# A gated DeltaNet layer with the row term of its exponents as a bias of the exponential, and a new order of work

### What does this kernel compute?

```python
g = jnp.cumsum(g.reshape(b, h, n, c), axis=-1)          # c = 64 tokens of a chunk
diff = g[..., :, None] - g[..., None, :]
decay = jnp.where(incl, jnp.exp(jnp.where(incl, diff, 0.0)), 0.0)
a_mat = jnp.where(strict, jnp.einsum('bhnid,bhnjd->bhnij', kb, k) * decay, 0.0)
ia = a_mat + jnp.eye(c, dtype=a_mat.dtype)
u = lax.linalg.triangular_solve(ia, vb, left_side=True, lower=True, unit_diagonal=True)
...
qk = jnp.where(incl, jnp.einsum('bhnid,bhnjd->bhnij', q, k) * decay, 0.0)
...
def step(s, xs):
    q_c, k_c, u_c, w_c, qk_c, sd_c = xs
    v_new = u_c - jnp.einsum('bhck,bhkv->bhcv', w_c, s)
    o_c = jnp.einsum('bhck,bhkv->bhcv', q_c, s) + jnp.einsum('bhij,bhjv->bhiv', qk_c, v_new)
    s = s * sd_c[..., None, None] + jnp.einsum('bhck,bhcv->bhkv', k_c, v_new)
    return s, o_c
```

### What was edited?

The row term, in float32, is now the bias of ScalarE's exponential (`brow`). A bias is one value per partition and the two heads of a tile have two, so each tile takes two exponentials of 256 columns. The `onehot` products and their constants are gone, and `columns` splits 8 values per token where it split 12. All window loops run over `NW + 3` steps and have a new order. The core of the diff; the window loops are cut to parts of TensorE's and ScalarE's:

```diff
@@ -75,7 +75,7 @@
         E_l = gb_("E_l", [128, 7])
         mask = [None] + [gb_(f"mask{lv}", [128, 64], BF16) for lv in range(1, 7)]
         emask = gb_("emask", [128, 128], BF16)
-        onehot = [gb_(f"onehot{k}", [96, 512], BF16) for k in range(2)]
+        brow = [gb_(f"brow{k}", [128, 4, 4]) for k in range(2)]
         sel = gb_("sel", [96, 8, 128], BF16)
         sm = lambda n: gb_(n, [128, 16, 16])
         beta, cg, clb, nbeg, kd0, sdec = [sm(n) for n in ("beta", "cg", "clb", "nbeg", "kd0", "sdec")]
@@ -89,8 +89,8 @@
         cssx = gb_("cssx", [128, 4, 4])
         lnv = gb_("lnv", [128, 4, 4])
         rk = gb_("rk", [128, 4, 2])
-        stg = gb_("stg", [128, 4, 12])
-        stm = gb_("stm", [128, 4, 12])
+        stg = gb_("stg", [128, 4, 8])
+        stm = gb_("stm", [128, 4, 8])
         spl = gb_("spl", [128, 4, 96], BF16)
         epsq = [gb_(f"epsq{i}", [128, 4, 2]) for i in range(2)]
         nber = [gb_(f"nber{i}", [128, 4, 4]) for i in range(2)]
@@ -292,9 +292,8 @@
                 w, t0 = wof(n), loc(n, c)
                 freed(e, ("row", w))
                 R = rowsT[w % 2]
-                mm(pbank(b), R[:, t0:t0 + 128], onehot[kh][:], True, False)
                 mm(pbank(b).rearrange("p (a b) -> p a b", b=128), ident[:], emask[:].unsqueeze(1).to_broadcast([128, 4, 128]),
-                   False, False)
+                   True, False)
                 for k in range(4):
                     h, typ = 2 * kh + k // 2, k % 2
                     m = mm(psum[:, b, k * 128:(k + 1) * 128], sel[:, 4 * typ + h, :], R[:, t0:t0 + 128], False, k == 3)
...
@@ -428,93 +427,129 @@
             mm(psum[:, LM, 0:256], Tri, gr2).then_inc(S("cum_done"), 1)
             mm(psum[:, LM, 256:512], onesF, gr2).then_inc(S("cum_done"), 1)
             e.wait_ge(S("const_ready"), 1)
-            for s in range(NW + 2):
-                w0, w1, w2 = s, s - 1, s - 2
-                if 0 <= w2 < NW:
+            for s in range(NW + 3):
+                w0, w1, w2, w3 = s, s - 1, s - 2, s - 3
+                if 1 <= w1 < NW:
+                    c_half(8 * w1 + 7, 0)
+                    c_half(8 * w1 + 7, 1)
+                if 0 <= w2 < NW:
+                    q_lv(2 * w2 + 1, 3)
+                    x_lv(2 * w2 + 1, 3)
+                    vv(2 * w2, 1)
+                if 0 <= w1 < NW:
+                    rows(w1)
+                if 0 <= w2 < NW:
+                    ktr(2 * w2 + 1, 0)
+                    m_lv(2 * w2 + 1, 4)
+                if 0 <= w1 < NW:
+                    ee(2 * w1, 0, 0)
+                if 0 <= w2 < NW:
...
@@ -726,7 +719,11 @@
                         freed(e, ("kk", n - 1, 1))
                     else:
                         e.wait_ge(S("aq"), 2 * n)
-                act(ex[x % 2][:], gbank(("e", n, c, kh)), AF.Exp).then_inc(gfree(("e", n, c, kh)), 1)
+                for h in range(2):
+                    cols = slice(256 * h, 256 * h + 256)
+                    i = act(ex[x % 2][:, cols], gbank(("e", n, c, kh))[:, cols], AF.Exp,
+                            bias=brow[wof(n) % 2][:, cc_(n, c), 2 * kh + h:2 * kh + h + 1])
+                i.then_inc(gfree(("e", n, c, kh)), 1)
 
             def gexp(n, c):
                 x = 2 * n + c
@@ -824,125 +821,123 @@
             act(fl(sdec), c2, AF.Exp).then_inc(S("gc"), 1)
             e.wait_ge(S("glsub"), 1)
             act(fl(kd0), f2(gl), AF.Exp).then_inc(S("gc"), 1)
-            for s in range(NW + 2):
-                w0, w1, w2 = s, s - 1, s - 2
+            for s in range(NW + 3):
+                w0, w1, w2, w3 = s, s - 1, s - 2, s - 3
+                if 1 <= w1 < NW:
+                    tap3(8 * w1 + 7)
+                if 0 <= w3 < NW:
+                    ycopy(2 * w3 + 1, 1)
+                if 0 <= w2 < NW:
+                    x_up(2 * w2 + 1, 3)
+                    vcopy(2 * w2, 1)
+                if 0 <= w1 < NW:
+                    rows(w1)
+                if 0 <= w2 < NW:
+                    ktv_copy(2 * w2 + 1, 0)
+                    vscale(2 * w2 + 1, 0)
+                if 0 <= w1 < NW:
+                    eexp(2 * w1, 0, 0)
+                if 0 <= w2 < NW:
+                    gexp(2 * w2 + 1, 1)
+                if 0 <= w1 < NW:
+                    eexp(2 * w1, 0, 1)
+                if 0 <= w2 < NW:
+                    x_up(2 * w2 + 1, 4)
+                if 0 <= w1 < NW:
+                    eexp(2 * w1, 1, 0)
+                if 0 <= w2 < NW:
+                    ycopy(2 * w2, 0)
+                    osquare(2 * w2, 1)
+                    ktv_copy(2 * w2 + 1, 1)
+                if 0 <= w1 < NW:
+                    eexp(2 * w1, 1, 1)
+                if 0 <= w2 < NW:
+                    x_up(2 * w2 + 1, 5)
+                    scopy(2 * w2, 1)
+                    vscale(2 * w2 + 1, 1)
+                    zsilu(2 * w2 + 1, 0)
+                if 1 <= w0 < NW:
+                    tap3(8 * w0)
                 if 1 <= w1 < NW:
                     silu(8 * w1 + 5)
-                    tap3(8 * w1 + 7)
-                if 0 <= w2 < NW:
-                    osquare(2 * w2, 1)
+                if 0 <= w1 < NW:
+                    x_up(2 * w1, 0)
                 if 1 <= w1 < NW:
                     silu(8 * w1 + 6)
...
                     x_up(2 * w1 + 1, 1)
-                    vscale(2 * w1 + 1, 0)
-                if 1 <= w0 < NW:
-                    tap3(8 * w0 + 6)
+                    gexp(2 * w1, 1)
                 if 0 <= w0 < NW:
                     stats(w0)
                 if 0 <= w1 < NW:
+                    scopy(2 * w1, 0)
+                    x_up(2 * w1 + 1, 2)
+                    gexp(2 * w1 + 1, 0)
+                if 1 <= w0 < NW:
+                    tap3(8 * w0 + 6)
+                if 0 <= w1 < NW:
                     osquare(2 * w1, 0)
-                    x_up(2 * w1 + 1, 2)
-                if 1 <= w0 < NW:
-                    silu(8 * w0 + 4)
-                if 0 <= w1 < NW:
-                    zsilu(2 * w1, 1)
-                if 0 <= w2 < NW:
-                    ycopy(2 * w2 + 1, 1)
-                if 0 <= w1 < NW:
-                    scopy(2 * w1, 0)
-                    zsilu(2 * w1 + 1, 0)
-                if 0 <= w0 < NW:
-                    rows(w0)
-                if 0 <= w1 < NW:
-                    x_up(2 * w1 + 1, 3)
-                if 0 <= w0 < NW:
-                    eexp(2 * w0, 0, 0)
-                if 0 <= w1 < NW:
-                    gexp(2 * w1 + 1, 0)
-                    vcopy(2 * w1, 1)
-                if 0 <= w0 < NW:
-                    eexp(2 * w0, 0, 1)
-                if 0 <= w1 < NW:
-                    x_up(2 * w1 + 1, 4)
-                    ktv_copy(2 * w1 + 1, 1)
-                if 0 <= w0 < NW:
-                    eexp(2 * w0, 1, 0)
-                if 0 <= w1 < NW:
-                    vscale(2 * w1 + 1, 1)
-                    scopy(2 * w1, 1)
-                if 0 <= w0 < NW:
-                    eexp(2 * w0, 1, 1)
-                if 0 <= w1 < NW:
-                    gexp(2 * w1 + 1, 1)
-                    x_up(2 * w1 + 1, 5)
             phase_end(e, 1)
 
             def out_stats(l, t):
...
@@ -1393,6 +1384,7 @@
                     e.wait_ge(S("row_mm"), w)
                 if w > 1:
                     freed(e, ("ks", 2 * w - 3, 1))
+                    freed(e, ("kk", 2 * w - 3, 1))
                 done(ts(rk[:], cssx[:, :, 0:4:2], 1.0, EPS, ALU.mult, ALU.add))
                 nt()
                 done(e.tensor_tensor(out=rk[:], in0=rk[:], in1=mhalf[:, 0:8].rearrange("p (a b) -> p a b", b=2),
@@ -1402,15 +1394,16 @@
                 done(ts(lk, lk, -0.5, 0.0, ALU.mult, ALU.add))
                 nt()
                 s4 = lambda a, j: a[:, :, 4 * j:4 * j + 4].rearrange("p c (k h) -> p c k h", h=2)
-                e.tensor_tensor(out=s4(stg, 0), in0=kb(lk), in1=hk(cg), op=ALU.subtract)
-                e.tensor_tensor(out=s4(stg, 1), in0=hk(clb), in1=kb(lk), op=ALU.add)
-                done(e.tensor_copy(out=stg[:, :, 8:12], in_=hd(cg)))
+                done(e.tensor_tensor(out=brow[k][:].rearrange("p c (k h) -> p c k h", h=2), in0=kb(lk), in1=hk(cg),
+                                     op=ALU.subtract))
+                e.tensor_tensor(out=s4(stg, 0), in0=hk(clb), in1=kb(lk), op=ALU.add)
+                done(e.tensor_copy(out=stg[:, :, 4:8], in_=hd(cg)))
                 done(e.tensor_tensor(out=nber[k][:].rearrange("p c (k h) -> p c k h", h=2), in0=hk(nbeg), in1=kb(rk[:]),
                                      op=ALU.mult))
                 done(e.tensor_tensor(out=kdr[k][:].rearrange("p c (k h) -> p c k h", h=2), in0=hk(kd0), in1=kb(rk[:]),
                                      op=ALU.mult))
                 nt()
-                hi, mid, lo = spl[:, :, 0:12], spl[:, :, 32:44], spl[:, :, 64:76]
+                hi, mid, lo = spl[:, :, 0:8], spl[:, :, 32:40], spl[:, :, 64:72]
                 done(e.tensor_copy(out=hi, in_=stg[:]))
                 nt()
```

(191 more changed lines are left out.)

314 lines of the change are left out of this document (90 added, 224 removed).

### What does the profiler show before the change?

The page is one execution under the profiler, slowest core; times in us unless marked ns, Lnnn a source line. Parts: engine busy times, 40 slices in busy tenths (PEclk is TensorE's granted clock), DMA queues, the critical chain, the costliest instruction groups (busy, mean ns, idle before and its releaser), DMA issues.

```text
span 1722.8 us, 43502 instructions; the slowest of 8 cores (1715.5 to 1722.8 us)
## 1 busy us (share of the span) xinstructions
PE 1529.6 (89%) x13500; PEld 862.0 (50%) x13500; DVE 1051.3 (61%) x1657; ACT 1015.4 (59%) x2254; POOL 955.6 (55%) x1705
## 2 busy tenths in 40 slices
PE   1657999889998999899998869989999999999997
PEld 1335556556665566556655534444444444444443
DVE  1637788889888888788888635564443344434221
ACT  3647899899999999899999843441111111111211
POOL 6647777777777777877677532233334333333233
PEclk9869999999999999999999979999999999999999
DMA  8231210100000010200003334445441221211242
GB/s 198 87 50 17 36 27 2 20 9 2 2 2 2 2 27 10 32 14 3 2 3 51 51 75 135 125 129 114 74 74 30 45 45 30 49 25 25 86 150 107
DMA packets 33533, 84.75 MB, mean 49 GB/s; under 512 B 3872, under 2 KB 4128, under 8 KB 33312
## 3 DMA queue, kind: packets, MB, share of 16 engines
q0 software_dynamic: 20496, 37.82, 14.0%
q1 hardware_dynamic: 12816, 44.15, 8.0%
HBM read 103.00 MB, written 16.78 MB: 70 GB/s over the span
## 4 chain that ended last, share of the span: by engine, by line
PE 54%; issue 13%; ACT 10%; DVE 9%; POOL 9%; DMA 2%; POOLq 1%; DVEq 0%; ACTq 0%; SPq 0%
PE psum L219 52%; DVE cacc L1001 4%; ACT L661 2%; ACT sc_t L661 2%; POOL xs L1649 2%; POOL rk L1398 1%; PE psum L220 1%; DMA AQ<-x 1%; DVE Mb L1002 1%; DMA wn<-pre_norm_w 1%; DVE U L1001 1%; ACT grow L661 1%; ACT kq L661 1%; DVE yb L1001 1%; ACT vn L661 1%
## 5 line engine op out<-in xcount | busy, mean ns | idle before, releaser
L1001 DVE SCALAR_TENSOR_TENSOR cacc<-psum,gcw,cacc 128x512 f32<-128x512 f32 x384 | 285.2, 746 | 22.7 <-ACT cacc L661 11.2
L219 PE MATMUL psum<-yT,scwa 128*128 128x512 bf16 x1024 | 225.2, 382 | 1.2 <-ACT yT L968 1.2
L219 PE MATMUL psum<-yT,gw 128*128 128x512 bf16 x1024 | 222.3, 379 | 0.0
L661 ACT ACTIVATE scrB<-psum 128x512 f32<-128x512 f32 x64 | 38.2, 597 | 289.8 <-PE psum L219 289.7
L219 PE MATMUL psum<-hT,yT 128*128 128x512 bf16 x768 | 190.6, 393 | 4.5 <-POOLq L170 2.6
L1001 DVE SCALAR_TENSOR_TENSOR U<-psum,E_l,U 128x512 bf16<-128x512 f32 x192 | 142.9, 744 | 63.5 <-PE psum L219 61.2
L661 ACT ACT_TABLE_LOAD x131 | 168.1, 1283 | 20.7 <-PE psum L219 13.4
L219 PEld LDWEIGHTS psum<-yT,scwa 128*128 128x128 bf16 x1024 | 100.9, 99 | 123.6 <-issue 5.0
L1002 DVE TENSOR_TENSOR sc_cu<-psum,scrA 128x512 f32<-128x512 f32 x64 | 44.3, 692 | 191.0 <-PE psum L219 188.4
L219 PEld LDWEIGHTS psum<-yT,gw 128*128 128x128 bf16 x1024 | 100.0, 98 | 121.0
L1002 DVE TENSOR_TENSOR Mb<-psum,mask 128x512 bf16<-128x512 f32 x192 | 132.1, 688 | 40.4 <-PE psum L219 37.1
(11 more groups left out here) (171 smaller groups left out, 3613.4 us busy)
## 6 DMA issues: line engine op xcount, KB each, us to landing
xs<-x SPq DMA_DIRECT2D x16, 512.0 KB, 4.4
scwa<-w_sc POOLq DMA_DIRECT2D x32, 256.0 KB, 6.4
mid<-xs SPq DMA_DIRECT2D x16, 512.0 KB, 5.3
xs<-mid SPq DMA_DIRECT2D x16, 512.0 KB, 3.2
gw<-w_sc POOLq DMA_DIRECT2D x32, 256.0 KB, 6.4
out<-xs SPq DMA_DIRECT2D x16, 512.0 KB, 2.6
AQ<-x SPq DMA_DIRECT2D x8, 512.0 KB, 6.6
yT<-x SPq DMA_DIRECT2D x8, 512.0 KB, 7.9
```

The source lines that it names most:

```text
L219: mm = lambda out, l, r, start=True, stop=True: e.matmul(out, lhsT=l, rhs=r, start=start, stop=stop)
L661: act = lambda out, i, f, **kw: e.activation(out=out, in_=i, func=f, **kw)
L1001: stt = lambda o, a, s, b, op0, op1: e.scalar_tensor_tensor(out=o, in0=a, scalar=s, in1=b, op0=op0, op1=op1)
```

### How long did it take before?

| | before |
|---|---|
| median of 3 runs | 1734.1 us (1731.28 to 1841.35) |
| the profiled execution, its own time | 1724.65 us |
| its span, slowest core | 1722.8 us |
| spans of the cores | 1715.5 to 1722.8 us |
| granted TensorE clock, mean of each core | 0.972 to 0.976 |
| PE busy | 1529.6 us (89%) |
| DVE busy | 1051.3 us (61%) |
| ACT busy | 1015.4 us (59%) |
| POOL busy | 955.6 us (55%) |

### What was predicted before the run?

It took TensorE and ScalarE together to bound the first layer's sixteen windows. With TensorE lighter by 30 us and ScalarE by 16 us (38 saved, 22 added), it took 1.5 us per window off, 24 us in all: 1710 us, between 1684 and 1740.

### Faster or slower?

The edit saved 1.1% of the run time.

The whole change takes 1711.0 us (median of 6 runs, from 1710.4) against 1732.9 us before (median of 6 runs, from 1722.7), 21.8 us less. The ratio is 0.9886 with a 95% interval of 0.9858 to 0.9913, 1.1% less. Some executions were disturbed, with cores of one die longer at a lower clock; the medians hold them and the ratios leave them out.

The account below looks back on a forecast made before the run.

Parts of the forecast that it names:

- the logarithm and the exponential share a table: First layer's windows, ScalarE: in the new order two table loads per window fall away, 15 times 2.57 us, 38 us.
- The split exponential: First layer, ScalarE: 128 exponentials of 512 columns become 256 of 256, 0.17 us more per pair, 22 us over the kernel.
- The missing product per tile: First layer, TensorE: one 512-column product fewer for each of 128 exponent tiles, at 0.236 us, about 30 us.
- Both have to become lighter: First layer's windows: TensorE and ScalarE are each busy 637 of 700 us, so a gain on one alone is mostly eaten.
- The waits: First layer: the new order may shorten or lengthen some remaining waits of 3 to 5 us per window; no separate size.

### Why was the prediction right in its number and wrong in a step?

The forecast was 1710 us, 24 us less, with both TensorE and ScalarE made lighter; 1711.0 us was measured. The main cause of the gain is the new order of the work: with the order alone, on the old arithmetic, the kernel took 1696.9 us beside 1723.7 us, and its first layer (up to the last scaling of its output, mean over the cores) ended 28.4 us earlier. The new arithmetic alone took 1742.2 us, 18.5 us slower than before. The forecast had it as a helper. In the whole change the first layer ended 22.9 us earlier, from 1013.1 to 990.2 us.

- That the logarithm and the exponential share a table, so that 30 loads fall away for 38 us of ScalarE: right. The loads fell from 131 to 101, 38.5 us. Taken out of the old order by themselves, with a copy in place of the logarithm, they moved the end of the first layer 15.3 us earlier.
- The split exponential was to cost 22 us of ScalarE: too small. It measured 0.857 us per tile against 0.641 us, 128 times 0.216 = 27.6 us; in the old order ScalarE was busy for 30.0 us more in all. The term was mis-sized because it compared scalings of 128 columns, which read their factor from a column, with exponentials of 512 columns that read none. An exponential of 512 columns with a column as bias takes 699 ns, without one 600 ns. With the split alone undone the first layer ended 10.3 us earlier.
- The missing product per tile was to be worth 30 us: wrong. "Both have to become lighter", with the products taken as TensorE's share of the gain, was the wrong step. Taking the products away by the new arithmetic alone made TensorE's busy time 10.7 us less, not 30 (1525.2 to 1514.5 us, medians of the cores whose trace has every product), and it just stood idle for longer: 86 us of the 700 us from 150 to 850 us where it was 63 us. The order alone left all products in and gained more than the whole change. The nearest comparison in the new order, with one exponential per tile in both, is the product kept against the product gone and a column as bias, with the smaller split of GpSimd. The second ended the first layer 4.7 us earlier, though ScalarE had 7.7 us more to do for the bias. So the arithmetic of the change cost more than it gave: 16.9 us in the old order, 5.6 us in the new one.
- The waits were left at a small gain in the sum. The order gave 28.4 us where its loads, taken out of the old order, gave 15.3 us. The other 13.1 us are the order's by subtraction; no run has them alone. Against the old order without these loads TensorE's idle time in 150 to 850 us is hardly shorter (53 to 55 us, then 52 to 54 us, on cores whose trace has every product), but the same products keep it busy for 1509.1 us in all where it was 1521.7 us. So the rows show them as products that overlap more, not as idle time saved; what in the order does this is open. The two parts don't simply add up: with two loads per window put back ahead of the logarithm, the new order ended the first layer at 1041.1 us, later than the old one at 1013.1 us, as TensorE then waited 2.6 us in each window for the logarithm to let go of its PSUM bank.
- Not foreseen: in all nine executions of the whole change that took 1710 to 1712 us, two to four cores had a lower mean clock (0.962 or less, against 0.97 and more on the rest). In the two profiled ones it was granted at 0.81 to 0.82 for a stretch behind the first layer. That costs such a core some 13 us (717 to 719 us from the end of its first layer to the end of the kernel, where most cores take 705 us), and the slowest core counts. The kernel before had it in one of nine such executions (1733.0 us against 1723.2 to 1724.7 us), and the new order on the old arithmetic, with a Silu ahead of each logarithm, in both of its two; its cause is open. It is why the end of the first layer tells the causes apart better than the time.

That the number came out is in good part luck. Errors cancelled: too much credit for TensorE's products and too little cost of the split exponential, against too little credit for the order, and then the lower clock. And the 24 us were taken off runs of the kernel before at 1734.1 us; beside the 1723.7 us that it took later, the whole change is 13 us faster, not 24.

### What carries over to other kernels?

Count the table loads that each order of ScalarE's functions makes, by which functions share a table, and look which engine waits at the place of a load: taking 30 loads out was worth 15 us in one order, and putting 32 in, with 16 short Silus, cost 56 us in another. Work moved from TensorE to ScalarE was a loss here in both orders, though TensorE's share of the whole span is 89% and ScalarE's 59%: in the windows ScalarE was as full as TensorE (637 us each of 700). Measure such an exchange apart from a new order, or the order's gain hides its loss. Price an instruction from rows with the same kinds of operands, not only the same size. Compare busy times only between cores whose traces hold the same number of instructions: in the order alone 174 products missing from a core's trace made its TensorE look about 10 us less busy.

### What did the runs show of the hardware that was not expected?

- Cores under the same program were granted different clocks in the same stretch: 0.81 to 0.82 on cores 2 and 3, 0.93 to 1.00 on cores 0 and 1, from 1000 to 1150 us, between the two levels of 1.2 and 2.4 GHz (0.5 and 1). TensorE was 96% to 99% busy in these windows on core 2 and 90% to 93% on core 0; ahead of them, from 940 to 1000 us, it was busy for 41 of 60 us on both. The Trainium skill, page "TensorE: Matmul & The Clock Gate", section "Seeing it yourself", tells of a peak-current limiter that takes a whole die to 81.2%. The value agrees with the rows; here a pair of cores of a die had it while the other pair hadn't.
- A bias read from a column added 0.1 us to an exponential of ScalarE: 699 against 600 ns for the same exponential of 512 columns. Halving the columns saves only 0.2 us of these 0.7 (493 ns at 256 columns), so two halves, which overlap a little, take 0.86 us.
- Table loads of 1.283 us each cost more than their own time here: 32 more, with 16 Silus of one column, lengthened the first layer by 56.5 us, with 45.9 us more of ScalarE's busy time. TensorE stood still for 2.6 us in each window until the logarithm behind the load had run, and its clock from 150 to 850 us was 0.95 to 0.97, where it was 0.99 to 1.00 without them; no run separates the two.
